# Fewer stationary columns in the last two levels of a tree, and a state update moved in front of its first level

### What is the reference?

```python
def step(S, inp):                      # one chunk, per head
    qb, kb, vb, gb = inp
    G = jnp.cumsum(gb, axis=2)
    diff = G[:, :, :, None, :] - G[:, :, None, :, :]
    decay = jnp.exp(jnp.where(causal, diff, -jnp.inf))
    A = jnp.einsum('bhtd,bhsd,bhtsd->bhts', qb, kb, decay)
    o = (jnp.einsum('bhts,bhsv->bhtv', A, vb)
         + jnp.einsum('bhtd,bhdv->bhtv', qb * jnp.exp(G), S))
    ...
```

### What was edited?

In levels 7 (m = 32) and 8 (m = 64) TensorE no longer takes all 128 keys of a head as stationary operand. It takes the m keys of each pair's second block: one matmul per head with 64 stationary and 64 moving columns at level 8, and two per head with 32 and 32 columns at level 7. At level 8 VectorE copies the 64 partitions that were written, without a mask. In BODY the first state update of the second group stands ahead of level 0, no longer behind it.

```diff
--- before.py
+++ after.py
@@ -13,6 +13,7 @@
 GROUP = 4
 KT = 8
 FIRST = 3
+TILED = 32
 RING = 3
 RAW = 3
 
@@ -59,7 +60,7 @@
        ("F", 7, 0, 7), ("turn", 6), ("F", 7, 7, 8),
        ("evac", 7), ("chain", 7), ("V", 1, 0, 0, 8)]
     + own("pw", 0, 1) + [("pgain",), ("pwout",), ("V", 1, 1, 0, 2), ("turn", 7), ("keys",), ("V", 1, 1, 2, 8), ("tok", 4), ("pairs", 0)]
-    + own("rg", 0, 1) + [("level", 0), ("state", 1, 1), ("V", 1, 2, 0, 4), ("level", 1), ("pairs", 1), ("V", 1, 2, 4, 8), ("level", 2)]
+    + own("rg", 0, 1) + [("state", 1, 1), ("level", 0), ("V", 1, 2, 0, 4), ("level", 1), ("pairs", 1), ("V", 1, 2, 4, 8), ("level", 2)]
     + own("rg", 2, 3, 4) + [("state", 1, 2), ("tok", 5), ("V", 1, 3, 0, 4), ("level", 3), ("V", 1, 3, 4, 8)]
     + own("rg", 5) + [("level", 4)] + own("rg", 6, 7) + [("rgout",), ("state", 1, 3), ("V", 1, 4, 0, 4), ("level", 5), ("V", 1, 4, 4, 8)]
     + out(0, 1, 2) + [("state", 1, 4), ("level", 6), ("V", 1, 5, 0, 4), ("level", 7), ("V", 1, 5, 4, 8)]
@@ -733,8 +734,11 @@
                 dst = AT.rearrange("p (h n two m) -> p h n two m", h=HEADS, two=2, m=m)[:, :, :, 0, :]
                 mask = masks[:, lvl:lvl + 1, :].rearrange("p a (n m) -> p a n m", m=m)
                 dve.wait_ge(at_ready, j)
-                dve.copy_predicated(dst, mask.bitcast(u32).to_broadcast(list(dst.shape)),
-                                    T1.rearrange("p (h n m) -> p h n m", h=HEADS, m=m)).then_inc(at_ready, 1)
+                if 2 * m == P:
+                    dve.tensor_copy(dst[m:P], T1[m:P].rearrange("p (h n m) -> p h n m", h=HEADS, m=m)).then_inc(at_ready, 1)
+                else:
+                    dve.copy_predicated(dst, mask.bitcast(u32).to_broadcast(list(dst.shape)),
+                                        T1.rearrange("p (h n m) -> p h n m", h=HEADS, m=m)).then_inc(at_ready, 1)
                 dve.wait_ge(tree, tree_count(lvl))
                 shape = [P, D // (2 * m), m]
                 dve.tensor_tensor(pair_half(Q[:], m, 0), pair_half(Q[:], m, 0), pair_total(m, 1).to_broadcast(shape),
@@ -1066,8 +1070,14 @@
                     m = LEVELS[j - 2]
                     pe.wait_ge(tree, 1 + 3 * (j - 2))
                     for h in range(HEADS):
-                        q = pair_half(Q[:, h * P:(h + 1) * P], m, 0)
-                        mm = pe.matmul(T1[:, h * P // 2:(h + 1) * P // 2], K[:, h * P:(h + 1) * P], q, start=True, stop=True)
+                        if m >= TILED:
+                            for n in range(P // (2 * m)):
+                                c, keys = h * P + 2 * n * m, slice(2 * n * m + m, 2 * (n + 1) * m)
+                                mm = pe.matmul(T1[keys, h * P // 2 + n * m:h * P // 2 + (n + 1) * m], K[:, c + m:c + 2 * m], Q[:, c:c + m],
+                                               start=True, stop=True)
+                        else:
+                            q = pair_half(Q[:, h * P:(h + 1) * P], m, 0)
+                            mm = pe.matmul(T1[:, h * P // 2:(h + 1) * P // 2], K[:, h * P:(h + 1) * P], q, start=True, stop=True)
                 mm.then_inc(lvl_done, 1)
                 levels[0] += 1
```

### Where does the old version spend its time?

How to read it: one execution, slowest core, us unless ns; L and a number is a source line. 1 busy time by engine, 2 the same in 40 slices (tenths; PEclk the granted TensorE clock), 3 DMA queues, 4 the chain that set the end, 5 groups by cost and what they waited for, 6 DMA issues and landing times. The chain is left out here.

```text
span 299.7 us, 3824 instructions; the slowest of 8 cores (296.9 to 299.7 us)
## 1 busy us (share of the span) xinstructions
PE 293.0 (98%) x1512; PEld 250.1 (83%) x1512; DVE 203.2 (68%) x235; ACT 134.6 (45%) x162; POOL 1.3 (0%) x7
## 2 busy tenths in 40 slices
PE   8999999999999999999999999999999999999992
PEld 8888888888888889889888888887888889888881
DVE  0799759977997466387274568599775956533692
ACT  3997546222436336436374422345142440504582
POOL 0000000000000000001000000000000000000000
PEclk9989999999999999999999999999999999999998
DMA  6994545132026563364653522262742519680101
GB/s 161 295 324 143 186 126 146 71 139 73 0 84 185 153 203 113 106 213 141 209 176 119 197 71 70 81 169 103 212 126 85 163 49 267 232 273 27 46 0 70
DMA packets 13985, 42.00 MB, mean 140 GB/s; under 512 B 1552, under 2 KB 4368, under 8 KB 13968
## 3 DMA queue, kind: packets, MB, share of 16 engines
q1 hardware_dynamic: 13680, 41.24, 44.6%
q10 hardware_dynamic: 288, 0.52, 0.6%
HBM read 41.23 MB, written 0.52 MB: 139 GB/s over the span
## 5 line engine op out<-in xcount | busy, mean ns | idle before, releaser
L563 DVE TENSOR_TENSOR w_lo<-w_raw,w_hi 128x1024 fp32r<-128x1024 f32 x51 | 61.9, 1223 | 47.6 <-ACT w_hi L380 46.4
L380 ACT ACTIVATE w_hi<-w_raw 128x1024 fp32r<-128x1024 f32 x51 | 53.9, 1058 | 40.9 <-DMA w_raw<-w_units 10.5
L924 PE MATMUL BW<-v_hi,h_hi 128*128 128x512 f32 x128 | 51.8, 404 | 0.0
L924 PE MATMUL BW<-v_lo,h_hi 128*128 128x512 f32 x128 | 50.0, 391 | 0.0
L924 PE MATMUL BW<-v_hi,h_lo 128*128 128x512 f32 x128 | 49.9, 390 | 0.0
L435 ACT ACTIVATE v_pre<-BW,rin 128x512 f32<-128x512 f32 x14 | 9.7, 691 | 55.7 <-PE BW L924 55.7
L924 PEld LDWEIGHTS BW<-v_lo,h_hi 128*128 128x128 f32 x128 | 24.0, 188 | 5.3
L924 PEld LDWEIGHTS BW<-v_hi,h_lo 128*128 128x128 f32 x128 | 24.1, 189 | 4.4
L924 PEld LDWEIGHTS BW<-v_hi,h_hi 128*128 128x128 f32 x128 | 24.1, 188 | 4.3
L416 ACT ACTIVATE FS<-FS 128x1024 f32<-128x1024 f32 x8 | 8.5, 1062 | 19.6 <-DVE FS L614 19.5
L624 DVE TENSOR_TENSOR_SCAN FS<-FS,zero 128x896 f32<-128x896 f32 x8 | 16.2, 2021 | 0.3
(11 more groups left out here) (202 smaller groups left out, 548.7 us busy)
## 6 DMA issues: line engine op xcount, KB each, us to landing
w_raw<-w_units SPq DMA_DIRECT2D x59, 512.0 KB, 4.3
rinB<-gains SPq DMA_DIRECT2D x3, 512.0 KB, 5.7
kT<-w_units SPq DMA_DIRECT2D x3, 512.0 KB, 5.8
w_raw<-w_first SPq DMA_DIRECT2D x7, 192.0 KB, 10.3
kT<-x_t SPq DMA_DIRECT2D x2, 512.0 KB, 8.1
v_own<-x_t SPq DMA_DIRECT2D x1, 512.0 KB, 10.1
S<-x_t SPq DMA_DIRECT2D x1, 512.0 KB, 10.2
Q<-x_t SPq DMA_DIRECT2D x1, 512.0 KB, 11.2
```

What stands on the lines that cost most here:

```text
L380: act.activation(like_raw(split_target(unit, w_hi, v_hi), n), raw(n), ACT.Copy).then_inc(hi_ready, 1)
L563: dve.tensor_tensor(like_raw(split_target(unit, w_lo, v_lo), n), raw(n), like_raw(split_target(unit, w_hi, v_hi), n).bitcast(f32), ALU.sub ...
L924: mm = pe.matmul(BW[:, t % 2 * HALF:(t % 2 + 1) * HALF], x[:, k, tile], w[:, cols], start=(k == 0 and i == 0), stop=(k == KT - 1 and i == ...
```

### What were the times without the change?

| what | value |
|---|---|
| time, median of 3 runs | 301.99 us (301.51 to 302.06) |
| the profiled execution | 301.57 us, span of its slowest core 299.7 us |
| spans of the 8 cores | 296.9 to 299.7 us |
| PE (TensorE matmul) busy | 293.0 us, 98% |
| PEld (TensorE weight load) busy | 250.1 us, 83% |
| DVE (VectorE) busy | 203.2 us, 68% |
| ACT (ScalarE) busy | 134.6 us, 45% |
| granted TensorE clock, mean of the slowest core | 0.989 |
| L1070, the levels' matmuls: passes in all | 96 |

### What happened to the run time?

The kernel now needs 0.6% less time.

The kernel with the change takes 299.77 us (median of 8 runs, 299.28 to 301.73) against 301.86 us before in the same runs (301.51 to 302.13). The ratio is 0.994, with a 95% interval of 0.9926 to 0.9955: 0.6% faster, about 2 us.

The account below looks back on a forecast made before the run. The prediction took TensorE, its matmuls busy for 98% of the span, to bound the kernel. Savings of 0.57 (reorder), 0.86 (level 8) and 0.35 us (level 7) sum to 1.78 us, giving 300.2 us, range 299.3 to 301.8 us.

Parts of the forecast that it names:

- TensorE sets the end, and what leaves its stream there leaves the time: Whole kernel: time taken from TensorE's stream comes off the end, so long as no feeder becomes late.
- The state update in front removes the wait of level 0 for VectorE's low part, minus 0.57 us: Level 0: 0.89 us of state update in front carries the products past VectorE's low part, saving 0.57 us.
- The 108 ns of a pass are the cost of its 128 stationary columns: Levels 7 and 8: stationary columns set the 108 ns per pass, since half the moving columns save nothing.
- The way to a slower kernel, a fixed cost of 108 ns for each pass: Rival: level 8 saves nothing, level 7 takes 1.73 us more, ending at 303.2 us; chance of slower 0.11.
- Level 8 at 54 ns a pass, minus 0.86 us: Level 8 on TensorE: loading 64 stationary columns gives 54 ns per pass, 0.87 us in all, saving 0.86 us.
- Level 7 near a floor of 54 ns a pass, minus 0.35 us, and 0.86 us at the best: Level 7, 32 passes: 27 ns each saves 0.86 us, a 54 ns floor saves nothing; estimate minus 0.35 us.
- Level 8's merge on VectorE, a plain copy now, is off the path: Level 8's 0.75 us merge becomes a copy; TensorE reads it over 3 us later, so no effect on the end.

### Why was the prediction right, and where two of its terms missed?

The main cause of the measured outcome is that TensorE, the engine that fills the span, spends less time in three places of its stream, at level 0, at level 7 and at level 8, and nothing behind them became late: the stretch from the last own product ahead of level 0 to the product behind level 8 went from 56.33 to 54.23 us (2.1 us less on every core), and what follows it took 36.5 us before and takes 36.6 us after. Levels 7 and 8 together are worth 1.52 us of the 2.09 us (0.98 and 0.54 in the traces; 1.41 us by the medians with the column change alone, 299.71 us against 301.12 us), and the reorder 0.56 us (0.73 us by the medians with the reorder alone, 300.39 us against 301.12 us).

- **TensorE sets the end, and what leaves its stream there leaves the time: right.** The pieces taken from its stream sum to 2.08 us, and the medians fell by 2.09 us (1.4 to 2.2 us by the interval, so the closeness of the two is chance). After the change its waits are empty from 200 us on.
- **The state update in front removes the wait of level 0 for VectorE's low part, minus 0.57 us: right, to the size.** Between the same two products around the group it is 2.60 us before and 2.04 us after, and with the reorder alone 2.04 us too. VectorE now ends the low part at 208.31, 0.5 us before the product that needs it.
- **The 108 ns of a pass are the cost of its 128 stationary columns: right.** With 128 stationary and only 32 moving columns, 16 passes still took 1.70 us. The way to a slower kernel, a fixed cost of 108 ns for each pass, falls with the 20 ns passes of level 7, and with 35 ns for passes of 32 and 32 columns at one position. The Trainium skill, "TensorE: Matmul & The Clock Gate", section "LDWEIGHTS (loading the stationary operand)", states that a load takes its columns divided by 1.2 in ns, whatever the rows. By that rule 128 columns are 107 ns, and the trace agrees (106 ns). An estimate from it for 64 and 32 columns is 53 and 27 ns; the runs show 66 and 35 ns at one position (with 32 moving columns), so below 128 columns the measurement decides.
- **Level 8 at 54 ns a pass, minus 0.86 us: mis-sized.** It took the cost as proportional to the stationary columns, and level 8 gave 0.54 us. A pass of 64 stationary columns at one position takes 67 ns, 1.08 us for the level, and the level starts 0.09 us later behind the group ahead of it: 1.71 - 1.08 - 0.09 = 0.54 us. On that last part the Trainium skill, "TensorEngine Tiling (Array Packing)", section "Key Properties", says that a change of the tiling mode drains the array. That would fit the later start, but no run here shows the drain itself.
- **Level 7 near a floor of 54 ns a pass, minus 0.35 us, and 0.86 us at the best: this step failed.** There is no such floor, and 27 ns was no bound either. A pass took 20 ns and the level 0.63 us, which made 0.98 us. The step took passes as one behind the other. But the kernel sends the matmuls of a head's two pairs to positions 32 and 96 of the array by turns (a position is where the stationary columns stand among the array's 128), and passes at different positions overlap: the same 32 passes took 1.13 us at one position, 1.00 us as 16 at one and then 16 at the other, 0.63 us by turns at two and 0.39 us at four. The Trainium skill, "TensorE: Matmul & The Clock Gate", section "Why this matters for your kernels", has the same for matmuls with few stationary columns, with a gain of 2.38 times from three positions at 512 moving columns; here, with 32 moving columns, two gave 1.8 times (1.13 to 0.63 us) and four 2.9 times.
- **Level 8's merge on VectorE, a plain copy now, is off the path: right, with less room than forecast.** It went from 0.75 to 0.69 us but waits behind a weight split; its result is there 2.1 us before TensorE's first load of it, and the new Q, which the same step of TensorE waits for, 1.4 us before. The forecast had counted over 3 us, with the times of the kernel before.

The forecast sum was 1.78 us. That it came as near to 2.1 us as it did is in part luck, because the two misses have opposite signs: 0.32 us too much for level 8, 0.63 us too little for level 7.

### What carries over to other kernels?

In a float32 matmul with few columns, look at which count sets the time of a pass, stationary or moving, by comparing two groups of the trace that share one of them; loading only the stationary columns that are used pays as far as the moving ones don't take over. Send small matmuls to different column positions by turns, inside the innermost loop: the order alone was worth 0.37 to 0.50 us of some 1 us here. And where an engine that fills the span waits for a chain on another engine, put work whose inputs have long been there in front of it.

### What did the runs show of the hardware?

- Passes at different column positions of TensorE overlap when matmuls at them come by turns, with float32 operands and all 128 rows in use: 35, 20 and 12 ns a pass at one, two and four positions (32 stationary, 32 moving columns). In runs of 16 at one position and then 16 at the other they hardly do (31 ns, and 53 ns against 59 ns with 64 moving columns). What saves the little that they do save is open. The position in the array is also the partition of the output, so the runs can't tell which of the two the overlap hangs on.
- At one position both column counts matter, and the costlier one seems to set the pass: 35 ns (32 and 32), 59 ns (32 and 64), 66 ns (64 and 32), 67 ns (64 and 64), 106 ns (128 and 32).
- A group with fewer stationary columns starts 0.32 us after the last values product where a full one starts after 0.23 us, and so it does behind a state update, counted from the update's start (0.98 us against 0.89). One group, 64 stationary and 32 moving columns at positions 0 and 64 by turns, started after 0.42 us. In the trace of the weight loads the first one of level 7 starts at 251.82, 0.01 us ahead of its matmul, where a full group's was loaded at 251.75 for a matmul at 251.97. What keeps the load from coming early stays open.
